# Weights of a hybrid encoder layer in other pieces, other staging, and a new static order

## The diff under test

The main part of w_in is laid out by the host as 32 pieces of 128 rows by 1024 numbers, each in one run of memory: a piece holds 2 x 128 rows of w_in by 512 columns (before: 128 rows by 1024 columns, cut out of rows of 4104 numbers). The pieces come in the order in which block 0 uses the columns, four of them to a group of 512 columns. Five staging buffers take the place of three; the two new ones share their memory with S32[1], ov, rr, zv, rv and mixG[0], and so the first uses of these wait for the last cast. A cast of w_in is now two instructions of 512 columns. The slot of nearly every stage is another, and the first three blocks' projection and token stages, and the last tile, have shifts of their own (HEAD, TAIL). Of the casts of w_in, 11 stand ahead of slot 0. The tables cut below are those of the delta rule (INVERSE, LEVEL, RECUR), where only slots and ranks are other ones.

```diff
@@ -49,53 +49,56 @@
 SLOTS = 19
 
 LOAD = {
-        "wc": (-61.1, -50.75, -44.75, -43.85, -43.4, -35.25, -35, -34.95, -27.45, -17.95, -17.2, -16.9, -16.6, -16.5, -16.2, -15.75, -15.65, -15.35, -12.65, -12.55, -12.05, -12.05, -12, -8.2, -3.1, 2.45, 4.7, 12.4, 13.35, 15.5, 22.8, 27.3, 32.2, 36, 38.25, 42.8, 49.8, 51.05, 51.75, 55.35)}
-FIRST = {"s0": (66.25, 0), "sbs": (66.75, 7), "s3x": (82.25, 4), "osx": (83.25, 0), "so": (75.5, 3)}
-
-PAIRS = {"q": [0, 2.25, 4.25, 11.25, 18.5, 20.75], "g": [5.75, 8.75], "z": [4.5, 12.75], "c": [24.5, 27.5],
-         "x": [26.75, 32.25], "b": [31.25, 44.75]}
+        "wc": [-89.95, -86.7, -76.35, -67.75, -50, -42.65, -35.35, -11.75, -2.35, -1.5, -0.15, 0.15, 0.45, 0.55, 0.6, 2.95, 4.5, 4.95, 5.55, 9.55, 9.6, 9.85, 9.9, 10.45, 10.7, 17.15, 18.55, 19.9, 24.45, 26.25, 27.35, 28.05, 39.5, 40.55, 43.5, 44.3, 49.55, 51.85, 55.8, 58.75]}
+FIRST = {"s0": (74.5, 4), "sbs": (67.5, 2), "s3x": (81.25, 1), "osx": (83.5, 1), "so": (75.5, 4)}
+
+HEAD = {"block": [-1.5, 0, 0], "token": [-25.5, -4.25, 0], "tile": [0, 0, 0, 0, 0]}
+TAIL = {"block": [0, 0], "token": [0, 0], "tile": [0, 0, 0, 0, 1]}
+
+PAIRS = {"q": [0, 3, 4.25, 11, 19, 21.25], "g": [5.75, 6.25], "z": [9, 13.75], "c": [24.75, 27.5],
+         "x": [26.5, 32.25], "b": [31.5, 48]}
 
 CHUNK = {"q": [20, 22, 24, 26, 16, 18], "g": [28, 30], "z": [12, 14], "c": [4, 6], "x": [8, 10], "b": [0, 2]}
 
 QCH = [4, 6, 8, 10, 0, 2]
 
-WBLK = [2, 3, 1, 0]
-
-TOKENS = {"xsq": (-5.25, 1, 3), "hb": (13.25, 5.25, 6), "xt": (17.75, 2.5, 0), "hT": (19.25, 3, 3),
-          "gu": (30.75, 2, 6), "dec": (34, 1.25, 1), "dexp": (34, 6, 6), "xrs": (7.75, 16.25, 2),
-          "ab": (21.75, 15.75, 2), "abe": (24.25, 10, 5), "gexp": (28.75, 2.25, 4), "gg": (29, 9, 1),
-          "tiny": (28.75, 0, 8), "egx": (31.25, 4.25, 7)}
+WBLK = [5, 6, 7, 3, 4, 1, 2, 0]
+NSTG = 5
+
+TOKENS = {"xsq": (-4.75, 0.5, 6), "hb": (12.5, 5.25, 6), "xt": (17.25, 2.75, 3), "hT": (18.75, 2.75, 4),
+          "gu": (31.25, 2, 7), "dec": (34.25, 1.75, 4), "dexp": (34, 6, 3), "xrs": (2.25, 11, 6),
+          "ab": (22.5, 15.5, 8), "abe": (24.25, 16, 4), "gexp": (29, 2, 6), "gg": (29.25, 11.25, 6),
+          "tiny": (30, 1.25, 4), "egx": (30.25, 4, 0)}
 SINGLE = ("xrs", "ab", "abe", "gexp", "gg", "tiny", "egx")
 
-AFTER = {"mm1": (0.25, 5), "ev": (2, 6), "hin": (1, 4), "hout": (5.25, 4), "tap": (2.25, 7), "conv0": (4, 5),
-         "conv1": (4.25, 1), "silu": (7, 0), "xtap": (0.5, 7), "xconv": (3.25, 1), "mixa": (8.25, 5),
-         "uh": (35.75, 5), "tq": (22, 5)}
+AFTER = {"mm1": (0.25, 4), "ev": (2, 4), "hin": (-2, 0), "hout": (4.75, 8), "tap": (2.25, 3), "conv0": (4.25, 4),
+         "conv1": (4.5, 4), "silu": (7.75, 6), "xtap": (2.25, 0), "xconv": (3.25, 8), "mixa": (5.5, 7),
+         "uh": (39.75, 8), "tq": (36.75, 1)}
 
 START = 47
...
@@ -119,12 +122,17 @@
 
     for i, at in enumerate(LOAD["wc"]):
         add(at, 9, "wc", i)
-        if i + 3 < 40:
-            add(at, 9.1, "wl", i + 3)
+        if i + NSTG < 40:
+            add(at, 9.1, "wl", i + NSTG)
     for stage, (slot, rank) in FIRST.items():
         add(slot, rank, stage, 0)
+    def edge(kind, i, n):
+        if i < len(HEAD[kind]):
+            return HEAD[kind][i]
+        return TAIL[kind][i - n] if i >= n - len(TAIL[kind]) else 0
+
     for b in range(nb):
-        p0 = 2 * SLOTS * (b - 1)
+        p0 = 2 * SLOTS * (b - 1) + edge("token", b, nb)
         if b:
             add(p0 - 2 * SLOTS + 19, 0, "xload", b)
         for stage, (slot, step, rank) in TOKENS.items():
@@ -133,7 +141,7 @@
             else:
                 for j in range(ntile(b)):
                     add(p0 + slot + step * j, rank, stage, b, j)
-        x0 = 2 * SLOTS * b
+        x0 = 2 * SLOTS * b + edge("block", b, nb)
 
         def after(slot, what, stage, x):
             add(x0 + slot + AFTER[what][0], AFTER[what][1], stage, b, x)
@@ -157,7 +165,7 @@
         after(0, "uh", "uh", 0)
         after(0, "tq", "tq", 0)
     for t in range(2 * nb - 1):
-        a = SLOTS * t + START
+        a = SLOTS * t + START + edge("tile", t, 2 * nb - 1)
         for stage, (slot, rank) in (INVERSE1 if t % 2 else INVERSE).items():
             add(a + slot, rank, stage, t)
         for v in range(1, NLEV + 1):
@@ -190,7 +198,7 @@
     ccq = din("ccq", [128, 12, n_sseq, 3])
     sg = din("sg", [n_sseq, 4, 128, 128])
     prm_d = din("prm", [128, P_TOT])
-    w_in = din("w_in", [D, DP])
+    w_in = din("w_in", [32, 128, 1024])
     w_ab = din("w_ab", [128, 8, 8])
     w_out = din("w_out", [D, D])
     ln_post = din("ln_post", [D])
@@ -288,7 +296,6 @@
         acc = [sb("acc%d" % i, [128, 2 * NT]) for i in range(2)]
         sza = sb("sza", [128, 4 * NT])
         mixA = [sb("mixA%d" % i, [128, 4, NT], BF16) for i in range(2)]
-        mixG = [sb("mixG%d" % i, [128, 4, 128], BF16) for i in range(2)]
         abx = sb("abx", [128, 2, 4])
         bsb = sb("bsb", [128, 2, 4])
         e1 = sb("e1", [128, 2, 4])
@@ -324,11 +331,13 @@
         tr = sb("tr", [128, 4, 64], BF16)
         t1t = sb("t1t", [64, 4, 64], BF16)
         yv = sb("yv", [64, 4, 64], BF16)
-        rv = sb("rv", [128, 4, 128], BF16)
-        zv = sb("zv", [128, 4, 128], BF16)
-        ov = sb("ov", [128, 4, 128])
-        rr = sb("rr", [128, 4, 128], BF16)
-        S32 = [sb("S32%d" % i, [128, 4, 128]) for i in range(2)]
+        stA = sb("stA", [128, D])
+        stB = sb("stB", [128, D])
+        S32 = [sb("S320", [128, 4, 128]), stA[:, 0:512].rearrange("p (h i) -> p h i", h=4)]
+        ov = stA[:, 512:1024].rearrange("p (h i) -> p h i", h=4)
+        rr, zv, rv, mixG0 = [stB[:, k * 256:k * 256 + 256].bitcast(BF16).rearrange("p (h i) -> p h i", h=4)
+                             for k in range(4)]
+        mixG = [mixG0, sb("mixG1", [128, 4, 128], BF16)]
         Sbf = sb("Sbf", [128, 4, 128], BF16)
         ss2 = sb("ss2", [128, 2])
         va2 = sb("va2", [128, 1])
@@ -417,7 +426,7 @@
             return ap[:, i * n:(i + 1) * n]
 
 
-        names = """d_cst d_raw d_small d_lnpost d_ab d_w0 d_w1 d_w2 d_x d_xr0 d_xr1 d_y0 d_y1 d_ca d_cq d_ta d_tq d_s0 d_so
+        names = """d_cst d_raw d_small d_lnpost d_ab d_w0 d_w1 d_w2 d_w3 d_w4 d_x d_xr0 d_xr1 d_y0 d_y1 d_ca d_cq d_ta d_tq d_s0 d_so
             wcv wab ident zero nega_e negA
             xsq va1 rstd1 hb hT abe e2 e1 sp g ne gseg gu egx dexp ring
             hin pre tap hout conv qkv szg sza ca ua uh ha xtap xconv accb mixa
@@ -451,13 +460,19 @@
         def wpiece(i):
 
             if i < 32:
-                c0, k = WBLK[i // 8] * 1024, i % 8
-                return w_in[k * 128:(k + 1) * 128, c0:c0 + 1024], w_in_bf[:, k, c0:c0 + 1024], k
+                c0, k = WBLK[i // 4] * 512, 2 * (i % 4)
+                return w_in[i], w_in_bf[:, k:k + 2, c0:c0 + 512], k
             k = i - 32
             return w_out[k * 128:(k + 1) * 128, :], w_out_bf[:, k, :], None
 
         def wstage(i):
-            return [xres[:, 0, :], xres[:, 1, :], yt[:]][i % 3]
+            return [xres[:, 0, :], xres[:, 1, :], yt[:], stA[:], stB[:]][i % NSTG]
+
+        def wdone(i):
+
+            return 2 * i if i <= 32 else 32 + i
+
+        WALL = wdone(40)
 
         class Once:
 
@@ -480,9 +495,9 @@
             e.dma_start(out=gU[0][:].rearrange("p h i -> p (h i)")[:, 0:384],
                         in_=cst_d[:, C_ID:C_TOT]).then_inc(s["d_raw"], 16)
             e.dma_start(out=wab[:], in_=w_ab).then_inc(s["d_ab"], 16)
-            for i in range(3):
+            for i in range(NSTG):
                 src, _, _ = wpiece(i)
-                e.dma_start(out=wstage(i), in_=src).then_inc(s["d_w%d" % (i % 3)], 16)
+                e.dma_start(out=wstage(i), in_=src).then_inc(s["d_w%d" % i], 16)
             e.dma_start(out=cst[:], in_=cst_d[:, 0:C_KEEP]).then_inc(s["d_cst"], 16)
             e.dma_start(out=hist_s[:], in_=ccq).then_inc(s["d_cq"], 16)
             e.dma_start(out=ha_s[:], in_=cca).then_inc(s["d_ca"], 16)
@@ -494,8 +509,8 @@
                                 in_=x_rows(b).rearrange("(j p) d -> p j d", p=128)).then_inc(s["d_x"], 16)
                 elif st == "wl":
                     src, _, _ = wpiece(i)
-                    w.wait_ge(s["wcv"], max(i - 2, 0))
-                    e.dma_start(out=wstage(i), in_=src).then_inc(s["d_w%d" % (i % 3)], 16)
+                    w.wait_ge(s["wcv"], wdone(i - NSTG + 1))
+                    e.dma_start(out=wstage(i), in_=src).then_inc(s["d_w%d" % (i % NSTG)], 16)
                     if i == 39:
                         e.dma_start(out=lnpost_bc[:], in_=ln_post.partition_broadcast(128)).then_inc(s["d_lnpost"], 16)
                 elif st == "tq" and (b == 0 or ends(b)):
@@ -511,7 +526,7 @@
                     else:
                         e.dma_start(out=o_cap[seq_of(b)], in_=ha[seq_of(b) % 2][:]).then_inc(s["d_ta"], 16)
                 elif st == "s0":
-                    w.wait_ge(s["wcv"], 40)
+                    w.wait_ge(s["wcv"], WALL)
                     for q in range(4):
```

(31 more changed lines are left out.)

## The program it belongs to

```python
h    = rmsnorm(x, ln_pre)                       # D_MODEL = 1024
proj = einsum('btd,dp->btp', h, w_in)           # 4104 columns
b_a, c_a, x_a, z_a, qkv, z_g, a_dec, b_beta = split(proj)
y_a  = b_a * causal_dwconv(c_a * x_a, width 3) * silu(z_a)
q, k, v = split(silu(causal_dwconv(qkv, width 4)))   # q, k L2-normalised, 4 heads x 128
o    = gated_delta_rule(q, k, v, g, beta, s0)   # chunks; state 128 x 128 per head
y_g  = rmsnorm(o, gdn_norm_w) * silu(z_g)
out  = concat([y_a, y_g]) @ w_out
y    = x + rmsnorm(out, ln_post)
```

## Where the time went without the edit

| | |
|---|---|
| median of 3 runs | 1914.0 us (lowest 1912.76) |
| the profiled execution, its time | 1915.69 us |
| its span on the slowest core (core 1) | 1914.1 us |
| spans of the eight cores | 1885.3 to 1914.1 us |
| TensorE busy | 1734.5 us, 91% |
| VectorE busy | 1575.2 us, 82% |
| ScalarE busy | 1258.7 us, 66% |
| GpSimd busy | 908.3 us, 47% |
| DMA | 131.60 MB, mean 69 GB/s |
| VectorE's casts waiting for pieces of w_in, first 200 us | 48.0 + 16.0 us |
| from issue to landing of a piece of w_in, min/median/max | 5.3/8.3/14.4 us |
| from issue to landing of a piece of w_out, min/median/max | 3.7/5.0/7.3 us |

### Its profile

One profiled execution on the slowest core, in us unless ns is written; L12 is line 12 of the kernel. 1 busy time (PEld: TensorE's weight loads), 2 busy tenths in 40 slices (PEclk: granted clock), 3 DMA queues, 4 the chain that ended last, 5 costly groups with the idle time before them and its releaser, 6 DMA issues.

```text
span 1914.1 us, 67013 instructions; the slowest of 8 cores (1885.3 to 1914.1 us)
## 1 busy us (share of the span) xinstructions
PE 1734.5 (91%) x22397; PEld 1342.6 (70%) x22397; DVE 1575.2 (82%) x3859; ACT 1258.7 (66%) x2749; POOL 908.3 (47%) x1485
## 2 busy tenths in 40 slices
PE   0179999999999999999999999999999999999973
PEld 0167777777777777777777777777777777777751
DVE  2377888888888888888888889888888888888872
ACT  0156667776677767776777777776677777777641
POOL 0033455445555455455554555445554555544541
PEclk9999999999999999999999999999999999999986
DMA  9961222212221222222222222222222222221113
GB/s 174 181 170 54 60 68 68 68 35 57 68 68 48 67 68 68 68 46 48 66 69 56 64 68 68 68 48 51 62 68 57 57 68 68 68 64 40 35 46 72
DMA packets 40816, 131.60 MB, mean 69 GB/s; under 512 B 4640, under 2 KB 10144, under 8 KB 40480
## 3 DMA queue, kind: packets, MB, share of 16 engines
q1 hardware_dynamic: 31120, 93.24, 16.9%
q0 software_dynamic: 9360, 34.08, 11.4%
HBM read 91.52 MB, written 35.79 MB: 67 GB/s over the span
## 4 chain that ended last, share of the span: by engine, by line
PE 62%; DVE 12%; issue 12%; ACT 6%; DMA 4%; POOL 1%; DVEq 1%; ACTq 0%; POOLq 0%; SPq 0%
PE ps_pP L559 29%; PE ps_pO L757 6%; PE ps_pT L757 6%; DVE sb_accq L959 4%; DMA sb_xres<-w_in 4%; PE ps_pP L588 3%; ACT sb_accq L819 3%; PE ps_pL L646 3%; PE ps_pP L550 2%; PE ps_pT L661 2%; PE ps_pL L651 1%; ACT sb_pre L809 1%; DVE sb_acc L983 1%; DVE sb_S L1063 1%; PE ps_pS L699 1%
## 5 line engine op out<-in xcount | busy, mean ns | idle before, releaser
L559 PE MATMUL ps_pP<-sb_hT,sb_w_in_bf 128*128 128x256 bf16 (+1 forms) x8448 | 1013.7, 273 | 30.7 <-ACT sb_sza L842 14.4
L559 PEld LDWEIGHTS ps_pP<-sb_hT,sb_w_in_bf 128*128 128x128 bf16 x8448 | 785.7, 98 | 136.8 <-issue 43.7
L959 DVE SCALAR_TENSOR_TENSOR sb_accq<-sb_pre,sb_prm,sb_accq 128x256 f32<-128x256 f32 (+1 forms) x1188 | 509.0, 496 | 45.3 <-ACT sb_accq L819 42.4
L860 ACT CAST sb_pq<-ps_pL 128x512 bf16<-128x512 f32 (+1 forms) x325 | 176.2, 542 | 37.5 <-PE ps_pL L651 22.7
L819 ACT ACTIVATE sb_accq<-sb_pre,sb_prm 128x256 f32<-128x256 f32 (+1 forms) x396 | 178.1, 498 | 17.1 <-POOL sb_pre L1153 1.5
L809 ACT COPY sb_pre<-ps_pP 128x512 f32<-128x512 f32 (+1 forms) x198 | 116.5, 588 | 85.8 <-PE ps_pP L559 85.5
L1211 POOL TENSOR_TENSOR sb_qsq<-sb_qkvT 128x512 bf16<-128x512 bf16 x65 | 67.8, 1042 | 190.9 <-ACT sb_qkvT L826 190.9
L1259 POOL TENSOR_TENSOR sb_rstd<-sb_va,sb_pw 128x1 f32<-128x1 f32 x65 | 36.1, 556 | 247.9 <-DVE sb_va L1095 247.9
L864 ACT CAST sb_yv<-ps_pL 64x256 bf16<-64x256 f32 x65 | 23.8, 366 | 181.2 <-PE ps_pL L668 181.2
L1034 DVE TENSOR_TENSOR sb_tm<-ps_pT,sb_tm 128x256 bf16<-128x256 f32 x260 | 109.1, 420 | 24.2 <-PE ps_pT L661 22.8
L826 ACT ACTIVATE sb_qkvT<-sb_accq 128x512 bf16<-128x512 f32 (+1 forms) x198 | 124.9, 631 | 5.4 <-DVE sb_accq L959 5.4
(11 more groups left out here) (176 smaller groups left out, 3659.5 us busy)
## 6 DMA issues: line engine op xcount, KB each, us to landing
sb_xt<-xp SPq DMA_DIRECT2D x32, 1024.0 KB, 7.3
sb_xres<-xp POOLq DMA_DIRECT2D x64, 512.0 KB, 6.0
yp<-sb_xres SPq DMA_DIRECT2D x64, 512.0 KB, 3.0
sb_xres<-w_in SPq DMA_DIRECT2D x22, 512.0 KB, 8.2
sb_yt<-w_in SPq DMA_DIRECT2D x10, 512.0 KB, 8.6
sb_xres<-w_out SPq DMA_DIRECT2D x5, 512.0 KB, 5.9
sb_yt<-w_out SPq DMA_DIRECT2D x3, 512.0 KB, 4.1
sb_xres<-sg SPq DMA_DIRECT2D x4, 256.0 KB, 6.4
```

Of the source, the lines that this page charges most:

```text
L559: ins = e.matmul(bank(kind, b, k)[:, hf * nt(b):(hf + 1) * nt(b)], lhsT=w_in_bf[:, kk, c * 128:(c + 1) * 128], rhs=hT[b % 2][:, kk, 0:nt(b ...
L860: e.copy(out=pq[x % 2][:, 0:n].rearrange("p k h i -> p (k h i)"), in_=pL[:, 0:256 * n]).then_inc(s["lqe"], 1)
L959: e.scalar_tensor_tensor(out=av[:, c], in0=pv[:, c, :, j:j + ln], scalar=cqw_t[:, c0 + c, j:j + 1], in1=av[:, c], op0=ALU.mult, op1=ALU.ad ...
```

## Measured

The edit saved 4.2% of the run time.

The kernel after takes 1833.0 us (median; 1830.2 the lowest) against 1913.7 us for the kernel before on the same chip. The ratio is 0.9575, with a 95% interval of 0.9553 to 0.9597: 81 us, or 4.2%. The prediction was 1894 us with a range of 1870 to 1913.

A forecast was written before the change was run, and what follows sets the result against it. The prediction took the kernel to be bound by TensorE from 200 to 1800 us, with TensorE waiting for weights before that. It summed 1914 - 18 (load) - 2 (tail) = 1894 us, 8 times in 10 between 1870 and 1913.

The forecast's parts named there:

- The step that put the new slots at zero: Steady part: new places bring zero, plus or minus 8 us, as TensorE idles under 2% there.
- The step that sized the load: Start, load of w_in: 220 GB/s for 19 MB is 86 us, 25 us sooner; between 5 and 25, 18 taken.
- the end follows the load nearly one to one: Start: the load sets the kernel's end; core 3 at 237 GB/s against core 1's 175 has a span 28.8 us shorter.
- the reason given, that a piece lies in one run of memory: Load of w_in: whole pieces laid out in one run, as w_out was, which moved at 333 GB/s; estimate 220 GB/s.
- Five stages let the queue run ahead.: Load of w_in at the old rate: the 32nd piece may come 5 us sooner, w_out being asked for later.
- Starting the first block after 4 pieces does not shorten this alone.: Start: no gain by itself, since block 0 needs all 32 pieces at about the same place in the order.
- both kernels have the same work from there on: After the last cast of w_in, at 111.34 us before: the two kernels have the same work; no size given.
- The tail: Last 60 us of the kernel: moved by one slot, 1 to 2 us at most.
- The strongest way to the other side: Load stays at 175 GB/s, set by shared memory; steady order adds 0.15 us to each of 65 tiles: 1918 us; no chance given.

## Afterwards

### Why the prediction was wrong

The direction was right; the time is 61 us below the one forecast and 37 us below the range. The measured outcome has two causes. The start is 50 us shorter, half of it because the rows of w_in no longer lie 16,416 bytes apart: with w_in in whole pieces and nothing else changed the kernel took 1889.8 us instead of 1914.2. Five staging buffers instead of three gave 6.5 us more and the earlier start of block 0 another 11. The long middle is 31 us shorter, because the new slots take away nearly all of TensorE's idle time: with them alone the kernel took 1885.85 us, 28.3 us less, although its last cast of w_in was 3 us later.

**The step that put the new slots at zero.** The prediction said that the places in the steady part bring zero plus or minus 8 us, as TensorE idles under 2% there. This is the costliest error. Its own number spoke against it: 1.86 us idle in each 100 us is 30 us from 200 to 1800 us, and the measured idle time from 400 to 1600 us was 26.9 of 1200 us (2.2%). "Under 2%" is small as a share but not against a gain of 20 us that was being summed. The list of waits showed where it was: short waits that recurred block after block, none longer than 0.7 us. In the kernel after it was 2.1 us of 1200, and TensorE did 13.05 matmuls per us instead of 12.74. The idle time was a bound on the gain and the forecast should have had part of it in the sum, with the whole in the range.

The Trainium skill, page "Perfetto Trace Analysis", section "Optimization Strategy", has the habit to follow here: find the gaps of the engine that limits, and the semaphore that each waits on; it calls the same gap repeating over a stretch a consistent bubble that can mean too few buffers. The trace agrees on the first (23 waits behind the z bank, 23 behind the b bank from 400 to 1600 us), but the buffers were not the lack: with the same two banks and other slots they went to none.

**The step that sized the load.** The prediction put the last cast of w_in at 86 us, 25 us sooner, by an estimate of 220 GB/s for 19 MB, and then shrank the 25 to 18. It called 220 half of the difference between 175 and 333 GB/s, but half is 254 GB/s, and 254 gives 75 us, 36 us sooner. With whole pieces alone, in the old three buffers, the last cast did begin at 86.4 us and the kernel was 24.4 us shorter. So the 25 held for that part, and so did the step that the end follows the load nearly one to one. That 220 fitted was partly luck: from 20 to 60 us the rate was 243 to 270 GB/s over the eight cores, and over the whole 86 us it was 233 GB/s for some 20 MB. Shrinking 25 to 18 out of caution was the wrong way, for in the kernel after, with five buffers, the rate was 293 to 317 GB/s and the last cast began at 71.9 us. The rows were at hand: core 1 before had moved 333 GB/s while it took w_out at a DMA share of 1.01, when w_in, at the same share, came at 175.

That the layout sets the rate was right, but not the reason given, that a piece lies in one run of memory. Cut out of rows 16,384 bytes apart instead of 16,416, the pieces came as fast (239 to 266 GB/s), and the kernel took 1889.65 us, in one execution.

**"Five stages let the queue run ahead."** Put at 5 us together with asking later for w_out, at the old rate, and at nothing beside a better one. With the new layout and slots and a late start of block 0, five stages instead of three were worth 6.5 us (1850.8 to 1844.25 us). What they buy was not seen ahead: once each piece is quick, three in flight no longer keep the DMA engines full (share 0.74 to 0.85 from 20 to 60 us with three, 0.99 to 1.01 with five).

**"Starting the first block after 4 pieces does not shorten this alone."** This step failed by 11 us (1844.25 us with the late start, 1833 us with the early one). Half of it is the last cast itself, which begins at 71.9 us with the early start and at 77.4 us with the late one. But the step also said that both kernels have the same work from there on. They have not quite: the lead grows from 5.5 us at the last cast to about 10 us at 110 us (635 matmuls by then, against 636 by 120 us with the late start). The token stages of the next blocks were moved ahead too, and they may be what makes this second half; it was not tried apart.

**The tail.** Put at 1 to 2 us. The matmul counts put the kernel after 80 to 82 us ahead where the one before is at 1700 us, and it is 81 us ahead at the end. Such a small term can be neither shown nor ruled out by that.

**The sum.** 24.4 us (whole pieces) + 28.3 (new slots, their later last cast included) + 6.5 (five stages) + 11.3 (early start) is 70.5 of 81 us. About 5 of the other 10 us come from the two large terms together: on cores whose load was equally quick, last cast at 84.6 and 84.8 us, the new slots gave 33.4 us (spans of 1849.8 and 1883.2 us). The rest, some 5 us, goes with the shape and order of the pieces, the shared buffers or two small tables (FIRST, TAIL); it stays open with which.

**The strongest way to the other side** was that the memory shared by eight cores sets the rate and that it stays at 175 GB/s. It fell: with all eight cores loading at once, every one moved at least 293 GB/s from 20 to 60 us.

### What to carry to other kernels

An idle share of the limiting engine, however small, is to be multiplied by the length of its stretch and set against the other terms; here 2% was over a third of the gain. Look at where each row of a large matrix starts in memory: one core's rate at a DMA share of 1.00 against the rate of another tensor at the same share tells whether the engines carry full loads. Slots of one static order belong together: the whole new set gave 28 us and four of its numbers alone cost 77 us, so a placement is to be judged as a whole.

### What the runs showed of the hardware

**Rows 16,416 bytes apart.** With rows 16,416 bytes apart, six of the eight cores moved 183 to 187 GB/s at a DMA share of 1.00 to 1.01. With rows 16,384 bytes apart, otherwise the same transfers, it was 239 to 266 GB/s at 0.80 to 0.89. Core 3 moved 263 GB/s already with the old rows, and core 2 216; in the run of the new slots alone it was core 4 that had 288 from 20 to 40 us, at the old rows too. So this distance of rows slows most cores and not all, and which one is spared changes; why was not found. The slowest core had the slow load in both of these traces.

The Trainium skill, page "DMA: Bandwidth & Descriptors", section "How a descriptor splits into AXI transactions", says that a descriptor which does not start on a 256-byte boundary begins with a transaction from the boundary below and pays for bytes that it doesn't use. By that a row of 4096 bytes would need one transaction more than 16, an estimate of 6%. The measured loss agrees in direction and is several times larger: 184 against 248 GB/s on core 0, 26% less. By the estimate the last cast, at 111.3 us, would have come under 7 us sooner; on the slowest core it came 22.8 us sooner, at 88.5 us.

The Trainium skill, page "HBM Reference", section "Specifications (TRN2)", gives each of two cores that share a memory domain some 358 GB/s while both stream. No core passed it: 293 to 317 GB/s from 20 to 60 us with all eight loading.

**The clock in the early start.** The early matmuls of block 0 are spread out between pieces, and some of them ran at half the clock. Timeline of the kernel after, then of the late start with five stages, both core 1 (start, us, engine, line, op), each with the window that shows the granted clock (its last three figures are clock, DMA share and GB/s):

```profile
38.74 5.28 PE L574 MATMUL ps_pP<-sb_hT,sb_w_in_bf 128*128 128x128 bf16 x48 [4.40 <-ACT sb_pre L824]
38.80:43.80 5.00, 5.00 (x48) 4.95 (x48) 4.07 (x13) 3.86 (x10) 1.62 (x8) 0.50 1.00 319
```

```profile
56.95 5.60 PE L574 MATMUL ps_pP<-sb_hT,sb_w_in_bf 128*128 128x128 bf16 x80
57.00:62.00 5.00, 5.00 (x74) 4.85 (x73) 1.85 (x7) 3.79 (x12) 1.30 (x4) 1.00 0.96 307
```

48 products took 5.28 us, 110 ns each, with a granted clock of 0.50 (38.8 to 43.8 us), which is 1.2 GHz; ahead of them, from 20 to 38 us, TensorE had been busy 8.41 of 18 us at 0.99, and then idle 4.4 us. In the other kernel 80 took 5.60 us, 70 ns each, at 1.00, or 2.4 GHz, after 24.5 us of waiting and 3.5 us of small products. It did not decide the outcome, since TensorE had time to spare there (busy 9.67 of 20 us from 40 to 60 us): the kernel with the slower early products ends 11 us sooner.
